# Adding the last layer norm's chunks in pairs on GpSimd, and multiplying the second gate tile behind the first

## The edit

GpSimd adds chunks 0 and 1, 2 and 3, 4 and 5 of `accT` and all four pairs of `squares` into a new buffer, `pairs`. The mean is summed from three pairs and the two last chunks, the variance from four pairs. The second gate tile's products move ahead of the end of the variance: in step s TensorE multiplies chunk s of tile 0 and chunk s-2 of tile 1. The signal that tile 1's weights are used comes once, at its end, with both counts.

```diff
+        pairs = zv(0, 7 * TOK).rearrange("p (a t) -> p a t", t=TOK)
...
+            for i in range(3):
+                pool.wait_ge(acc_last, 2 * i + 2)
+                pool.tensor_tensor(pairs[:, i, :], accT[:, 2 * i, :], accT[:, 2 * i + 1, :], ALU.add).then_inc(acc_paired, 1)
+            for i in range(4):
+                pool.wait_ge(squared, 2 * i + 2)
+                pool.tensor_tensor(pairs[:, 3 + i, :], squares[:, 2 * i, :], squares[:, 2 * i + 1, :], ALU.add).then_inc(squares_paired, 1)
...
-            for k in range(KD):
+            for i in range(3):
+                pe.wait_ge(acc_paired, i + 1)
+                pe.matmul(PS[:, MEAN_BANK, 0:TOK], mean_w, pairs[:, i, :], start=(i == 0), stop=False)
+            for k in (6, 7):
                 pe.wait_ge(acc_last, k + 1)
-                ins = pe.matmul(PS[:, MEAN_BANK, 0:TOK], mean_w, accT[:, k, :], start=(k == 0), stop=(k == KD - 1))
+                ins = pe.matmul(PS[:, MEAN_BANK, 0:TOK], mean_w, accT[:, k, :], start=False, stop=(k == KD - 1))
             ins.then_inc(mean_ps, 1)
...
-                if k % 4 == 3:
-                    ins.then_inc(gate_used, 1)
+                if k % 4 == 3 and (tile, k) != (1, 3):
+                    ins.then_inc(gate_used, 2 if tile == 1 else 1)
...
-            for k in range(KD):
-                pe.wait_ge(x2_low, k + 1)
-                gate_chunk(0, k)
-                pe.wait_ge(squared, k + 1)
-                ins = pe.matmul(PS[:, VAR_BANK, 0:TOK], mean_w, squares[:, k, :], start=(k == 0), stop=(k == KD - 1))
+            for s in range(KD + 2):
+                if s < KD:
+                    pe.wait_ge(x2_low, s + 1)
+                    gate_chunk(0, s)
+                if s >= 2:
+                    gate_chunk(1, s - 2)
+                if s % 2 and s >= 3:
+                    i = (s - 3) // 2
+                    pe.wait_ge(squares_paired, i + 1)
+                    ins = pe.matmul(PS[:, VAR_BANK, 0:TOK], mean_w, pairs[:, 3 + i, :], start=(i == 0), stop=(i == 3))
             ins.then_inc(var_ps, 1)
-            for tile in range(1, KD):
+            for tile in range(2, KD):
```

More of the change, by code:

```diff
@@ L348, in trunk_step @@
         ple_moved = sem("ple_moved")
+        acc_paired = sem("acc_paired")
+        squares_paired = sem("squares_paired")
         mean_ps = sem("mean_ps")
```

## The computation

```python
x = layer_norm(ALPHA * x + ff, ln2_g, ln2_b)      # mean and variance over 1024 features
x = x + jax.nn.sigmoid(x @ ple_w_gate) * (p @ ple_w_proj)
```

## The kernel as it stood

| | before |
|---|---|
| time, median of 3 runs | 842.57 us (842.24 to 844.46) |
| the profiled execution | 843.89 us, span 841.7 us |
| TensorE busy | 815.8 us (97%) |
| VectorE busy | 380.7 us (45%) |
| ScalarE busy | 271.4 us (32%) |
| GpSimd busy | 40.1 us (5%) |
| gate products, L1800 | 192, 32.4 us busy |
| mean sums, L1795 | 16 instructions for 8 products, 792.84 to 797.14 us in the chain |
| GpSimd's earlier add of one 128x320 chunk, L628 | 0.86 us each |

### Its profile

The page is one execution under the profiler, slowest core; times in us unless marked ns, Lnnn a source line. Parts: engine busy times, 40 slices in busy tenths (PEclk is TensorE's granted clock), DMA queues, the critical chain, the costliest instruction groups (busy, mean ns, idle before and its releaser), DMA issues.

```text
span 841.7 us, 13486 instructions
## 1 busy us (share of the span) xinstructions
PE 815.8 (97%) x4983; PEld 563.5 (67%) x4983; DVE 380.7 (45%) x849; ACT 271.4 (32%) x508; POOL 40.1 (5%) x52
## 2 busy tenths in 40 slices
PE   4999999999989999999999999999999999999997
PEld 4999999999969555555545555555654654654696
DVE  6434487758387523423413413413413413413585
ACT  2335557754464620220220220220220220220463
POOL 1111102100002400000000000000000000000000
PEclk9999999999999999999999999999999999999999
DMA  7596524557913299999999999999999999999201
GB/s 238 164 257 196 190 90 161 166 199 280 366 51 140 100 373 382 424 387 381 423 382 384 423 383 382 424 384 382 424 384 381 424 386 380 424 385 376 100 1 63
DMA packets 66042, 249.02 MB, mean 296 GB/s; under 512 B 5856, under 2 KB 37040, under 8 KB 41440
## 3 DMA queue, kind: packets, MB, share of 16 engines
q1 hardware_dynamic: 64848, 244.70, 73.9%
q0 software_dynamic: 1152, 3.95, 1.6%
q10 hardware_dynamic: 16, 0.02, 0.0%
HBM read 245.62 MB, written 3.03 MB: 295 GB/s over the span
## 4 chain that ended last, share of the span: by engine, by line
PE 88%; DVE 7%; DMA 2%; ACT 1%; SPq 1%; issue 0%; PEldq 0%; ACTq 0%
PE PS L1685 26%; PE PS L1411 20%; PE PS L1701 13%; PE PS L1715 9%; PE PS L1654 9%; PE PS L1800 2%; DMA weight_ring<-in_w_in_dram 1%; PE PS L1694 1%; DMA expert_ring<-in_ln_in_b_dram 1%; PE PS L1662 1%; DVE xs L937 1%; PE PS L1376 1%; DVE parts L1241 1%; PE PS L1383 1%; PE PS L1795 1%; DVE split L1314 0%
## 5 line engine op out<-in xcount | busy, mean ns | idle before, releaser
L1685 PE MATMUL PS<-expert_ring,z 128*64 128x512 f32 x1024 | 223.7, 594 | 0.0
L1411 PE MATMUL PS<-parts,split 128*128 128x320 f32 x1344 | 200.1, 310 | 1.7 <-PEq L1401 1.1
L1411 PEld LDWEIGHTS PS<-parts,split 128*128 128x128 f32 x1344 | 197.2, 188 | 3.2 <-issue 1.9
L1685 PEld LDWEIGHTS PS<-expert_ring,z 128*64 128x64 f32 x1024 | 71.9, 137 | 139.1 <-issue 138.8
L1701 PE MATMUL PS<-expert_ring,z 128*64 128x512 f32 x512 | 113.7, 596 | 0.8 <-ACT z L831 0.8
L1281 DVE TENSOR_TENSOR split<-PS,split 128x512 fp32r<-128x512 f32 x64 | 44.3, 692 | 142.3 <-ACT split L836 141.9
L973 DVE TENSOR_TENSOR split<-weight_ring,split 128x512 fp32r<-128x512 f32 x106 | 76.1, 735 | 68.6 <-ACT split L651 68.5
L827 ACT ACTIVATE z<-PS 128x256 f32<-128x256 f32 x32 | 12.3, 383 | 276.2 <-PE PS L1685 276.2
L651 ACT ACTIVATE split<-weight_ring 128x512 fp32r<-128x512 f32 x112 | 69.2, 629 | 94.9 <-PE PS L1411 82.3
L1268 DVE SCALAR_TENSOR_TENSOR z<-PS,z 128x256 f32<-128x256 f32 x32 | 15.5, 485 | 182.3 <-ACT z L827 182.3
L1654 PEld LDWEIGHTS PS<-marks,parts 128*128 128x128 f32 x640 | 78.7, 191 | 14.0 <-issue 13.8
(11 more groups left out here) (235 smaller groups left out, 539.3 us busy)
## 6 DMA issues: line engine op xcount, KB each, us to landing
expert_ring<-in_exp_w_dram SPq DMA_DIRECT2D x192, 1024.0 KB, 10.1
weight_ring<-in_w_in_dram SPq DMA_DIRECT2D x36, 512.0 KB, 4.4
weight_ring<-in_w_out_dram SPq DMA_DIRECT2D x8, 512.0 KB, 4.5
expert_ring<-in_ple_w_gate_dram SPq DMA_DIRECT2D x2, 2048.0 KB, 11.0
weight_ring<-in_w_branch_b_dram SPq DMA_DIRECT2D x4, 512.0 KB, 4.0
weight_ring<-in_w_branch_a_dram SPq DMA_DIRECT2D x4, 512.0 KB, 5.1
weight_ring<-in_shared_w_dram SPq DMA_DIRECT2D x4, 512.0 KB, 7.2
xs<-in_x_prompt_dram SPq DMA_DIRECT2D x2, 512.0 KB, 4.8
```

Of the source, the lines that this page charges most:

```text
L1411: ins = pe.matmul(out, w[:, wp, :], xT[:, xp, k0 + k, :], start=(start and k == 0 and (wp, xp) == (0, 0)), stop=(stop and k == 3 and wp == 1))
L1685: ins = pe.matmul(PS[c, 2 + j, :], xgT[:, k, P * j + 64 * e:P * j + 64 * e + 64], w13(j, e, k), start=(k == 0), stop=(k == KD - 1))
```

## A guess before measuring

VectorE's chain from the variance to the first turn, then TensorE, bounds the end. Start 0.8 us earlier, way to the variance 9.9 instead of 8.1 us: about +1.1 us, 843.7 us; predicted 843.9 us, range 842.3 to 846.6.

## Measured

The kernel needs nearly the same time, 0.21% more.

| | before | after |
|---|---|---|
| time, median of 20 runs each | 843.09 us (842.24 to 846.46) | 844.88 us (843.51 to 847.97) |
| ratio, with its 95% interval | | 1.0021 (1.0013 to 1.0028) |
| the profiled execution | 843.89 us, span 841.7 us | 843.51 us, span 841.8 us |
| end of the last scatter product | 792.83 us | 791.10 us |
| from there to the end of the span | 48.9 us | 50.7 us |

The account below looks back on a forecast made before the run.

Parts of the forecast that it names:

- its allowance for the clock: For half clock in TensorE's new waits near the end: 0.2 us, between the sum's 843.7 us and the predicted 843.9 us.
- the sum of +1.1 us: Last 50 us: earlier start and longer way to the variance together make the end about 1.1 us later, 843.7 us.
- The end moves with the variance, as TensorE waits for VectorE ahead of the first turn: Last 50 us: variance 1.1 us later delays the end equally, if TensorE reaches the first turn no later than VectorE.
- TensorE's saved time turns into waiting: TensorE, 3.8 us of sums removed: waits about 2.2 us ahead of the fourth tile's products, 2.1 us ahead of first turn.
- The start of the gate products: First gate chunk after mean and filler: near 798.1 instead of 798.9, 0.8 us earlier.
- the time from the first gate chunk to the variance: 16 gate chunks and four sums, 9.4 us, plus about 0.5 us waiting: 9.9 us, where it was 8.1 us.
- GpSimd's sums would stay hidden behind the other engines: GpSimd's sums of 0.86 us stay hidden, since VectorE delivers chunks in pairs 0.9 to 1.7 us apart.
- The rival, a fall of the clock in the new waits: Half clock after TensorE's waits adds 3.6 us for one gate tile: 847 us; slower by over 0.3% had chance 0.23.

## Afterwards

### Why the prediction was right

The prediction was 843.9 us against 842.57 us, +1.3 us with its allowance for the clock, in a range of 842.3 to 846.6 us, and 0.72 for a change within 0.3%. Measured were 844.88 us against 843.09 us, +1.8 us (0.21%, interval 0.13% to 0.28%). The direction and the mechanism hold; the sum of +1.1 us behind it, made for the last stretch of the kernel, was 0.7 us short of the stretch's 1.8 us.

That the measured times differ by 1.8 us as well is in part luck. Outside the span from the first to the last instruction the kernel before spends 2.2 us and the changed one 1.7 us, in every run, so the stretch accounts for 1.3 us of the measured difference. In twelve further runs of the changed kernel it was these 1.3 us (844.43 us beside 843.15 us). What is left of the first twenty runs' 1.8 us may come from their long runs, 7 of 20 over 846 us, whose cause is open (below). The prediction had neither term, but for 0.2 us that it allowed for the clock.

**The main cause.** Multiplying the second gate tile ahead of the end of the variance makes TensorE finish the variance 2.0 us later (16.2 us after the last scatter product instead of 14.2), and the reciprocal that starts VectorE's chain of gate tiles comes 1.8 us later. The first turn of the result follows the reciprocal by 14.4 us in both kernels, and the end follows the turn by 19.5 us. So the 1.8 us arrive at the end of the span whole. With the second tile put back behind the variance, and all of GpSimd's pairs kept, the variance came after 13.3 us, the stretch took 47.8 us instead of 50.7, and the kernel took 842.08 us beside 843.51 us (0.9980, interval 0.9971 to 0.9989). With the second tile's move alone, and nothing on GpSimd, the variance came after 16.9 us and the kernel took 845.73 us beside 843.15 us (1.0031, 1.0020 to 1.0042).

**"The end moves with the variance, as TensorE waits for VectorE ahead of the first turn": shown for this kernel, but the turn is not the only way.** With the changed kernel's first turn moved behind the sixth gate tile, so that TensorE no longer waits there for VectorE, the variance was as late as before that move, and the end came 2.0 us sooner: 842.57 us beside 843.15 us (0.9986, 0.9975 to 0.9997). That is about the size of the wait, 1.91 us. But with the turn moved in the same way and the second tile behind the variance the kernel took 840.96 us, and its end came another 2.2 us sooner. There the lateness goes chiefly through the wait of 2.18 us ahead of the fourth tile, whose weights VectorE splits after the reciprocal: 1.8 of the 2.2 us stand at the first turn already.

**"TensorE's saved time turns into waiting": shown, with its sizes.** Seven sums of 0.54 us were saved (TensorE's busy time fell from 815.8 to 812.5 us in one profile and to 811.4 in another), and TensorE waited 2.18 us ahead of the fourth tile (predicted about 2.2) and, at full clock, 1.91 us ahead of the first turn (predicted 2.1).

**The start of the gate products, predicted 0.8 us earlier: 1.0 us.** The mean's three pairs on GpSimd are a real gain. With them alone, and everything else as before, the kernel took 842.37 us beside 843.51 us (0.9983, 0.9974 to 0.9992); some 0.5 us of that gain is the time outside the span.

**The term that was mis-sized: the time from the first gate chunk to the variance.** It was put at 9.9 us (16 gate chunks and four sums, 9.4 us, and 0.5 us of waiting) and took 11.1 us. The step that failed was that GpSimd's sums would stay hidden behind the other engines. While GpSimd adds squares, VectorE's instructions for the low halves of the rows, which TensorE waits for, take 693 ns on average instead of 548, one of them 1.25 us. With TensorE's work the same, GpSimd's adds of squares left out, and half of the variance with them, they took 552 ns again and this part 10.2 us: 0.9 of the missing 1.2 us. The other 0.3 us remain beside the 9.4 us of products; they were not taken apart further. The error in the start, 0.2 us, went the other way, and the variance was 2.0 us later instead of 1.1.

What the adds do to VectorE has a rule in the Trainium skill, in SBUF — State Buffer, section "SBUF: two separate sides": a VectorE instruction with two SBUF inputs and a GpSimd instruction that reads SBUF take turns at a shared pair of ports, for whole instructions. This case's trace agrees: the instruction with both inputs in SBUF was lengthened, at most to 1.25 us where it began within 0.01 us of a GpSimd add of 0.89 us, and the subtraction with one input in PSUM kept its 477 ns (481 ns before). Also the additions from PSUM beside GpSimd's adds for the mean took 3.48 us in all, as before.

**The rival, a fall of the clock in the new waits: it happens, but it is not the stretch's 1.8 us.** The prediction put one such fall at 3.6 us; the three in the profiles cost 1.5 to 1.7 us. In one profile of the changed kernel the clock was halved to 1.2 GHz for about 3.3 us behind the 2.18 us wait; two tiles took 8.84 us instead of 7.35, and the slack of the next wait swallowed it (0.42 us instead of 1.91). In another profile of the same kernel it did not fall, and the way from the last scatter product to the end was the same, 50.6 and 50.7 us. With idle products put into both waits to keep TensorE busy the clock stayed at full speed and the median did not fall (845.00 us beside 843.51 us). In profiles of two variants it fell ahead of the first turn, and there 1.6 to 1.7 us did reach the end. Of the changed kernel's runs 10 of 32 took over 846 us, of those with both waits filled 0 of 11. These long runs may hold falls ahead of the turn, but no run over 846 us was profiled, the two profiled runs with such a fall took 845.28 and 844.86 us, and filling one wait alone left long runs either way (2 of 6 and 2 of 9), so their cause stays open. So does why a variant with the second tile five chunks behind the first, whose variance came 0.6 us sooner, had 4 of 7 runs over 846 us.

**GpSimd's sums of squares brought nothing even without the second tile.** Kernels with the mean's pairs only and with all pairs had their variance after 13.2 and 13.3 us, and with the first turn moved as well both had 0.9972 and 0.9973 of the time before. What the pairs spare TensorE they cost on VectorE, whose low halves took 692 ns beside GpSimd's adds here too, and TensorE waited for them. The fastest kernel found takes the mean's pairs and moves the first turn behind the sixth tile: 840.07 us beside 843.00 us (0.9972, 0.9961 to 0.9982).

### What to carry to other kernels

Before useful work is moved into an engine's gaps, look at what that engine owes to others next: here TensorE had 3.8 us less to do and the kernel became 1.8 us slower, because the one small result that starts VectorE's chain came behind work that nobody waited for. An add given to GpSimd is free only if what VectorE runs at that moment is not slowed by it; compare the mean duration of VectorE's instructions with and without it, separately for those that read PSUM. When one wait is moved away, look for the next one behind it: with the first turn out of the way the same lateness still cost 2.2 us through another wait. And measure a late stage from its own start: the spans were 841.7 and 841.8 us, while the stage was 1.8 us longer.

### What was not expected of the hardware

A wait of about the same length does not always halve TensorE's clock. In the profiles of the changed kernel and its variants, 2.18 us of waiting was followed by half clock once and by full clock in several others; 1.91 and 1.92 us were followed by half clock in one profile each and by full clock in others. Each of these three falls cost 1.5 to 1.7 us.

The time outside the span, from the first to the last instruction, was about 0.5 us shorter in every kernel with GpSimd's adds near the end (1.7 to 1.9 us) than in the two kernels without them (2.2 us). No run here shows why.
